# Longer chunk rows for the split operands of two transformer blocks in one fp32r kernel

### What does this kernel compute?

```python
def first_block(...):
    for l in range(DEPTH):
        proj = rms_norm(h, norm_mix_pre[l]) @ w_in[l]          # 512 x 1024
        mix = jnp.concatenate([y_attn, y_conv, y_gdn], axis=-1) @ w_out[l]
        h = h + rms_norm(mix, norm_mix_post[l])
        ... h @ w_q, mem @ w_kv, o @ w_o                       # memory attention
        h = h + rms_norm(swiglu_ffn(hn, w_gate_up[l], w_down[l]), norm_ffn_post[l])

def second_block(...):                                         # 512 tokens and 256 of context
    for i in range(DEPTH):
        h_lat = rms_norm_2(x_lat, norm_g[i]) * (1.0 + sc_l[:, None, :]) + sh_l[:, None, :]
        h_ctx = rms_norm_2(x_ctx, norm_g[i]) * (1.0 + sc_c) + sh_c
        ... h_lat @ w_in, h_ctx @ w_in, attention or convolution, ... @ w_out
```

### What does the change do?

The row of a chunk becomes 528 words (2,112 bytes) in `a_hi` and `a_lo`, where it was 512 (2,048 bytes), and 784 words (3,136 bytes) in `b_hi` and `b_lo`, where it was 770 (3,080 bytes). The same elements are read and written as before, so the added words stay unused. An unused buffer of 32 words behind `tmp` goes. The region that holds the first block's operands grows by 224 words (896 bytes), and all that lies behind it, `f_hi`, `f_lo`, `m_hi` and `m_lo` among it, moves by as much. `tmp` moves by 256 words, and `sq`, `sqacc` and `spread` by 224.

```diff
+BW = 784
+AW = 528
...
-            a_hi = sb(a1, "a_hi", [P, KC, S], f32r)
-            a_lo = sb(a1, "a_lo", [P, KC, S], f32r)
+            a_hi = sb(a1, "a_hi", [P, KC, AW], f32r)
+            a_lo = sb(a1, "a_lo", [P, KC, AW], f32r)
             tmp = sb(a1, "tmp", [P, KC, S])
             with ExitStack() as a1n:
-                sb(a1n, "columns", [P, KC * 4])
                 sq = sb(a1n, "sq", [P, 2, S])
...
-            b_hi = sb(a3, "b_hi", [P, KC, S + M + 2], f32r)
-            b_lo = sb(a3, "b_lo", [P, KC, S + M + 2], f32r)
+            b_hi = sb(a3, "b_hi", [P, KC, BW], f32r)
+            b_lo = sb(a3, "b_lo", [P, KC, BW], f32r)
             e_gate_a = sb(a3, "e_gate_a", [P, 2, S + M])
         with ExitStack() as a4:
-            sb(a4, "inputs", [P, KC * (S + M + 2) * 2])
+            sb(a4, "inputs", [P, KC * BW * 2])
...
-        sb(top, "region_a", [P, KC * (S + M + 2) * 2 + KC * M])
+        sb(top, "region_a", [P, KC * BW * 2 + KC * M])
```

### Where does the old version spend its time?

One profiled execution on the slowest core, in us unless ns is written; L12 is line 12 of the kernel. 1 busy time (PEld: TensorE's weight loads), 2 busy tenths in 40 slices (PEclk: granted clock), 3 DMA queues, 4 the chain that ended last, 5 costly groups with the idle time before them and its releaser, 6 DMA issues.

```text
span 2608.0 us, 34824 instructions
## 1 busy us (share of the span) xinstructions
PE 2521.2 (97%) x13342; PEld 2032.3 (78%) x13342; DVE 1656.2 (64%) x3162; ACT 1137.7 (44%) x2105; POOL 0.2 (0%) x4
## 2 busy tenths in 40 slices
PE   8999999999999999999999999999999999999998
PEld 6878888678888878788986788887876666888666
DVE  6666565464446776665753644478586676499774
ACT  4336444443332243464444422233446677232573
POOL 0000000000000000000000000000000000000000
PEclk9999999999999999999999999999999999999999
DMA  4220043123326522201421233375110000122311
GB/s 163 89 73 17 26 129 99 55 78 101 97 97 226 170 80 87 72 10 45 134 89 58 81 97 97 105 245 177 49 49 17 17 17 17 65 88 66 85 47 49
DMA packets 74083, 219.37 MB, mean 84 GB/s; under 512 B 21312, under 2 KB 21568, under 8 KB 73152
## 3 DMA queue, kind: packets, MB, share of 16 engines
q1 hardware_dynamic: 48384, 176.29, 20.9%
q10 hardware_dynamic: 25536, 40.87, 4.8%
HBM read 215.03 MB, written 2.10 MB: 83 GB/s over the span
## 4 chain that ended last, share of the span: by engine, by line
PE 82%; DVE 12%; ACT 4%; issue 2%; DMA 0%; ACTq 0%; DVEq 0%
PE bank L580 20%; PE bank L582 19%; PE bank L581 19%; PE bank L833 4%; PE bank L797 4%; DVE c_y L2366 3%; PE bank L807 3%; DVE w_lo L546 2%; PE bank L1405 1%; PE bank L1392 1%; PE bank L611 1%; PE bank L613 1%; PE bank L612 1%; PE bank L700 1%; ACT w_hi L539 1%
## 5 line engine op out<-in xcount | busy, mean ns | idle before, releaser
L580 PE MATMUL bank<-a_hi,w_hi 128*128 128x512 f32 (+1 forms) x1480 | 591.9, 400 | 19.8 <-DVE w_lo L546 14.4
L539 ACT ACTIVATE w_hi<-w_raw 128x1024 fp32r<-128x1024 f32 x334 | 353.5, 1060 | 568.5 <-PE bank L582 533.2
L582 PE MATMUL bank<-a_hi,w_lo 128*128 128x512 f32 (+1 forms) x1480 | 577.8, 390 | 0.0
L581 PE MATMUL bank<-a_lo,w_hi 128*128 128x512 f32 (+1 forms) x1480 | 577.2, 390 | 0.0
L546 DVE TENSOR_TENSOR w_lo<-w_raw,w_hi 128x1024 fp32r<-128x1024 f32 x334 | 407.8, 1223 | 233.5 <-ACT w_hi L539 232.6
L580 PEld LDWEIGHTS bank<-a_hi,w_hi 128*128 128x128 f32 (+1 forms) x1480 | 277.0, 187 | 88.3 <-issue 14.5
L582 PEld LDWEIGHTS bank<-a_hi,w_lo 128*128 128x128 f32 (+1 forms) x1480 | 276.8, 187 | 60.6
L581 PEld LDWEIGHTS bank<-a_lo,w_hi 128*128 128x128 f32 (+1 forms) x1480 | 277.1, 187 | 57.5 <-issue 1.4
L580 PE MATMUL bank<-b_hi,w_hi 128*128 128x512 f32 (+2 forms) x688 | 253.6, 369 | 3.5 <-DVE w_lo L546 2.2
L581 PE MATMUL bank<-b_lo,w_hi 128*128 128x512 f32 (+2 forms) x688 | 244.4, 355 | 0.0
L582 PE MATMUL bank<-b_hi,w_lo 128*128 128x512 f32 (+2 forms) x688 | 244.2, 355 | 0.0
(11 more groups left out here) (410 smaller groups left out, 3963.5 us busy)
## 6 DMA issues: line engine op xcount, KB each, us to landing
w_raw<-w_tiles SPq DMA_DIRECT2D x334, 512.0 KB, 3.5
mod_raw<-mod_tiles ACTq DMA_DIRECT2D x48, 512.0 KB, 4.0
d_bias<-rpb_rows ACTq DMA_DIRECT2D x16, 224.0 KB, 4.0
hT<-xT ACTq DMA_DIRECT2D x8, 256.0 KB, 5.9
m_in<-memT ACTq DMA_DIRECT2D x2, 1024.0 KB, 4.8
mod_cond<-cond_rows ACTq DMA_DIRECT2D x2, 1024.0 KB, 5.4
out<-hT ACTq DMA_DIRECT2D x8, 256.0 KB, 2.2
ctx_sq<-ctxT ACTq DMA_DIRECT2D x1, 1024.0 KB, 7.5
```

The costliest lines, as they stand in the source:

```text
L539: act.activation(w_hi[:, t % SPLIT, :], w_raw[:, t % RAW, :], ACT.Copy).then_inc(sem("w_rounded"), 1)
L580: pe.matmul(o, wh, hi[:, k, :n], start=k == 0, stop=False)
L581: pe.matmul(o, wh, lo[:, k, :n], start=False, stop=False)
L582: mm = pe.matmul(o, wl, hi[:, k, :n], start=False, stop=k == kc - 1)
```

### How fast was the old version?

| | us |
|---|---|
| median of 3 runs | 2607.79 |
| lowest, highest | 2606.99, 2609.78 |
| profiled execution: span | 2608.0 |
| TensorE matmul busy | 2521.2 (97%) |
| TensorE weight load busy (overlaps it) | 2032.3 (78%) |
| VectorE busy | 1656.2 (64%) |
| ScalarE busy | 1137.7 (44%) |
| DMA moved | 219.37 MB, 84 GB/s |

### What did the forecast say?

The prediction took TensorE to bound the kernel wherever the change acts; its only term was 6.6 us gained on `b`, so 2607.8 - 6.6 = about 2601 us, with a range from 2590 to 2619.

### Did it help?

Run time went up by 0.53%.

The changed kernel took 2621.04 us (median of 4 runs, 2620.12 to 2624.46), the kernel before 2607.39 us in the same comparison. The ratio is 1.0053 with a 95% interval from 1.0041 to 1.0065: 13.7 us slower where 6.6 us faster was forecast, and 2 us beyond the upper end of the forecast's range, 2619 us.

A forecast was written before the change was run, and what follows sets the result against it.

The forecast's parts named there:

- TensorE's pace alone sets the change: Windows with products of `b` and `f`: TensorE always busy, instructions and waits unchanged, so time moves only through read and write pace.
- The products of `a` keep their 390 ns, since their starts within 64 bytes stay: 512-column matmuls of `a`: claimed to stay at 390 ns, as their starts within 64 bytes do not change.
- `b` reaches the pace of `a` once its rows are multiples of 64 bytes, for 6.6 us: 512-column matmuls of `b`: equal starts within 64 bytes may bring 395 to 390 ns, gaining 3 x 440 x 5 ns.
- The slow pace of `f` is traffic: Matmuls of `f`: their 395 ns was put down to DMA moving 233 GB/s there, so no gain was given.
- The way in which it would end slower: Larger-unit place counts: three quarters of `a` chunks slow, 16.5 us lost, moved `f` wins 5.3, about 2619 us; slower 0.32.

### Why was the prediction wrong?

The main cause of the loss is this. In this kernel a matmul of 512 columns runs at 227 ns from start to start where the moving chunks and the weight tiles all start on the same place within 256 bytes (their addresses differ by a multiple of 256), and at about 232 or 233 ns elsewhere. The kernel before had all chunks of `a` on the weights' place (`a_hi` lies 42,240 = 165 x 256 bytes behind `w_hi`), and rows of 2,112 bytes took six of the eight off it. That cost 20.4 us over 4,600 matmuls. `f_hi` lay 57,472 = 224.5 x 256 bytes behind `a_hi`, so off the place, and the change put it on it.

With the rows of `a` alone put back to 2,048 bytes the changed kernel took 2600.5 us in place of 2621.0. On the kernel before, which took 2608.1 us beside these runs, the weight tiles moved by 128 bytes gave 2627.6 us, `a` moved by 128 bytes 2631.8 us, and both moved together 2600.0 us.

A unit larger than 256 bytes does not fit: of the chunks of `a` in the changed kernel the first and the fifth lie a multiple of 256 bytes from the weights, but only the fifth a multiple of 512, and both average 230 ns.

Point by point:

- **TensorE's pace alone sets the change: right.** From first to last matmul the profiled execution of the changed kernel is 14.7 us longer than that of the kernel before, and 20.4 - 6.9 + 0.3 = 13.8 us of it are the pace of the 512-column matmuls of `a`, `f` and `b`.
- **The products of `a` keep their 390 ns, since their starts within 64 bytes stay: wrong, and this is the step that failed.** They went to 395 and 396 ns, and all matmuls of `a` together lost 20.4 us where the forecast had nothing. The unit that counts is larger than 64 bytes: `a` moved by 128 bytes with its rows unchanged costs 24.3 us, and its starts within 64 bytes are then the same as before. The trace held the warning, and the forecast gave it too little weight: `f`, with rows as even as those of `a`, never fell below 390 ns.
- **`b` reaches the pace of `a` once its rows are multiples of 64 bytes, for 6.6 us: wrong.** It stayed at 395 ns (+0.3 us in all). Its new rows are 3,136 = 12.25 x 256 bytes, so, like those of `a`, six of its eight chunks are off the weights' place, and before, with rows of 3,080 bytes, nearly all were.
- **The slow pace of `f` is traffic: wrong.** `f` gained 6.9 us by moving 896 bytes, with 256 GB/s of DMA beside it from 1715 to 1765 us, where the kernel before had moved 199. Moving the weight tiles in its stead gave the same 7.0 us. The Trainium skill says in "SBUF — State Buffer", Who interferes with whom, that only the port pair which VectorE and GpSimd share causes contention. As far as DMA goes the trace agrees, by these two windows; the reading of `f` as slowed by traffic went against both.
- **The way in which it would end slower: right in its main part and nearly in size.** It had `a` fall by chance on the good place within a larger unit, three quarters of its chunks lost, 16.5 us, and `f` winning 5.3 us, and so 2619 us. The runs show 20.4 us and 6.9 us, and 2621.0 us. What it did not have is that the good place is the weights', and so moves with them, and that the two chunks of `a` left on it lose some 3 ns too. The forecast gave slower a chance of 0.32; the minimum of `f`, 390 ns against 387 of `a`, would have borne more.

In the changed kernel the chunks of `a` on the weights' place do not get all of the pace back: by the starts in the trace they average 230 ns, the others 232 ns. So the loss of a matmul off the place seems to reach into its neighbours. In `f` before, nearly every second matmul took 237 or 238 ns and the ones between 229 or 230 ns, though all were off the weights' place by the same 128 bytes, which fits that. Why it alternates is not shown.

What the relation stands for inside the chip is not shown. The moving chunk of one matmul and the weights of the next are read in overlapping time, by the rows of weight loads beside a TensorE that is busy without a break, so a clash of these two reads is a natural reading. But no run took the weight loads away, so it is argued and not shown. The Trainium skill holds against it: in "TensorE: Matmul & The Clock Gate", Step-by-step: what each phase is for, it says that TensorE has two independent SBUF read ports and that loading the next weights does not take read bandwidth from the running matmul. The runs here differ from that in effect: moving nothing but the weight tiles (and what lies behind them, by 512 bytes) cost `a` 23.0 us and gave `f` 7.0 us. The measurement decides that the place of the weights matters to the pace, by about 2%; whether a port is the reason stays open.

### What carries over to other kernels?

This was seen in one kernel and one number format. In a kernel like it, bound by a stream of 128 x 128 weight loads and 512-column fp32r matmuls, lay the weight tiles and the moving operand's chunks on the same place within 256 bytes, and check each buffer that is ever the moving operand: a buffer elsewhere in the allocation order can shift them all. A row stride that is no multiple of 256 bytes breaks this for half of the chunks or more, even if it is a multiple of 64 or 128. If two operands of the same shape show a mean differing by 5 ns, look at their minima and addresses before putting it down to traffic.

### What did the runs show of the hardware?

- The relation between places, not a place, sets the pace: weights and `a` both 128 bytes further on run as fast as before (+0.6 us over 4,600 matmuls), either alone costs 23.0 or 24.3 us.
- Being off by 64, 128 or 192 bytes costs about the same in the changed kernel: chunks of `a` that start so far past the weights' place average 232.8, 232.3 and 232.0 ns, against 227 ns for all chunks of before.
- At 256 columns the place changes the rhythm and not the pace: `m_hi` and `m_lo` moved by 896 bytes, as `f` did, from 128 bytes off onto the weights' place. Before, their matmuls took mostly 117, 120 or 123 ns from start to start; on the place 698 of 754 took 120 ns. The sum over 758 undisturbed ones changed by under 0.3 us.
